# A weight stream with two sets of split halves instead of three, four landing buffers instead of two, another order of matmuls, and a gate chain moved by half a piece or one

## Chip, cores and metric

One NeuronCore of one Trainium2 chip runs the whole program. The metric is the device time of one execution in microseconds (us), as the median of several runs. TensorE is called PE here, VectorE DVE, ScalarE ACT, GpSimd POOL and SyncE SP.

## What is computed

The reference is two small language-model blocks in a row, in float32, on one sequence of 256 tokens with a model width of 2048. The first block has an HGRN2 mixer beside an RG-LRU mixer, then an mLSTM mixer, each followed by a gated per-layer embedding. The second block runs two layers, and each of them does this:

```python
h = rms_norm(x, attn_norm_g[l])
proj = h @ w_in[l]
y_ssd = ssd_mixer(z, xbc, dt_raw, ...)      # ends: rms_norm(y * silu(z))
y_mla = mla_mixer(q_a, kv_a, k_rope, ...)
x = x + concatenate([y_ssd, y_mla], axis=-1) @ w_out[l]
...
x = x + memory_cross_attention(rms_norm(x), rms_norm(mem), ...)
x = x + swiglu(rms_norm(x), w_gate[l], w_up[l], w_down[l])
```

Nearly all the work is the product of 256 tokens with some 600 MB of float32 weights, each weight used once.

## The kernel before

**Stream.** All weights are cut into 585 pieces of at most 128 partitions x 2048 columns (1 MB), numbered through the whole program. SP loads piece p into `raw[p % RAW]` (line 429) as soon as the low half of piece p - RAW is done. ACT copies it into a rounded high half `whi[p % SETS]` (`split_hi`, line 439), and DVE subtracts that from the raw piece to get the low half `wlo[p % SETS]` (`split_lo`, line 447). PE multiplies the piece with activations that are split into halves in the same way. Before the change RAW is 2 and SETS is 3.

**Order on the engines.** Each engine's program is written out by hand. In `act_gemm` and `dve_gemm` the step of piece p is: split piece p + SETS, which waits until PE has finished piece p; then `then(eng, p)`, the steps of other work that are put at p; and behind a chunk's last piece the evacuation of its PSUM banks. In `pe_gemm` PE waits for the low half of piece p, does its matmuls, tells `piece_done`, and runs its own steps put at p. A step at p - 0.5 runs on PE in the middle of piece p, and on ACT and DVE ahead of a gemm's first piece.

**Three forms of matmul.** In the form `fm` the weights are the stationary operand. A piece holds 8 blocks k of 256 columns, so 2 tiles of 128 columns. For each block k there are two matmuls with the high weights (line 536, 512 moving columns: both activation halves) and then two with the low weights (line 538, 256 moving columns). Each of the two tiles has its own PSUM bank. A chunk whose weights have one tile only (`rows`, width 80 or 16) runs this same code. In the forms `tm` (lines 528 to 530) and `tm1` (lines 520 to 522) the activations are stationary.

**Stages.** The gemms in order are hgrn, lru, e_out_a, e_out_b, ple0, gate0, mlstm, mlstm_gate, o_out, ple1, gate1, and for each layer l of the second block ssd, qk, z, va, out_a, out_b, xq, xkv, xo and three pairs of up and down (the FFN). The pieces of one layer from ssd on are counted by an index idx: ssd is idx 0 to 20, qk 21 to 25, z 26 to 33 (four chunks of two pieces), va 34 and 35, and out_a begins at 36. `layer_at(eng, l, idx, step)` puts a step there.

**The z gate.** When chunk j of z is evacuated, ACT takes silu of it (`z_gate`, line 1524), DVE multiplies the SSD output by it (`z_times`, line 1950), ACT squares the product (line 1528), and PE sums the squares over partitions with a matmul of ones (`square_sums`, line 1298). For each pair of chunks (g) follow the root on ACT (`z_roots`, line 1532), its reciprocal and the scaling on DVE (`z_norm`, lines 1954 and 1957), and the high and low halves (`z_high`, line 1538; `z_low`, line 1963). out_a needs these halves: the first group at k = 0, the second at k = 4. MLA attention steps (lines 1320, 2048 and others) begin at idx 34.

**Other steps named below.** `quad(j)` makes the halves of a quarter of the first activations (lines 2216 and 2314). `prep` at piece 6 computes constants on ACT and DVE. The RG-LRU steps stand at pieces 1, 3 and 5 of e_out_a. In ssd and mlstm, DVE runs four convolution taps for each chunk (lines 741 and 743). In the gates DVE's product and sum (lines 727 and 729) are followed by squares on ACT (line 560).

Of the kernel before, what the change touches and what calls it, by code (L numbers as in the profile page):

```python
# [33 lines left out]
EPS = 1e-6  # L34
RAW = 2
SETS = 3
NEG = -1e30
# [98 lines left out]
def build(nc, dram, out_ap):  # L136
    ctx = ExitStack()
    with ctx:
# [14 lines left out]
        raw = [sb(f"w_raw{i}", [P, 2048]) for i in range(RAW)]  # L153
        whi = [sb(f"w_hi{i}", [P, 2048], F32R) for i in range(SETS)]
        wlo = [sb(f"w_lo{i}", [P, 2048], F32R) for i in range(SETS)]
        other_half = sb("other_half", [P, 2, T])
# [252 lines left out]
        def sp_stream(sp):  # L409

            def x_part(j):
                sp.dma_start(x_raw[:, 4 * j:4 * j + 4, :], dram["xT"][:, 4 * j:4 * j + 4, :]).then_inc(S(f"xT_loaded{j}"), 16)

            def x_tokens():
                for t in range(NT):
                    sp.dma_start(res[:, t, :], dram["x"][0, t * P:t * P + P, :]).then_inc(S(f"x_loaded{t}"), 16)

            for name in cuts_of:
                for c in plans[name]:
                    for j in range(c.q):  # L420
                        p = c.p + j
                        if p < 4:
                            x_part(p)
                        if p == 4:
                            x_tokens()

                        wait(sp, S("lo_ready"), p - RAW + 1)
                        k, w = piece_shape[p]
                        sp.dma_start(raw[p % RAW][:, 0:k * w], dram[f"s_{name}"][p - first_piece[name], :, 0:k * w]
                                     ).then_inc(S(f"piece_landed{p % RAW}"), 16)  # L430

        def split_hi(act, p):
# [3 lines left out]
            wait(act, S(f"piece_landed{p % RAW}"), 16 * (p // RAW + 1))  # L436
            wait(act, S("piece_done"), p - SETS + 1)
            n_ = piece_shape[p][0] * piece_shape[p][1]
            act.activation(whi[p % SETS][:, 0:n_], raw[p % RAW][:, 0:n_], ACT.Copy).then_inc(S("hi_ready"), 1)  # L439

        def split_lo(dve, p):

            if p >= PIECES:
                return
            wait(dve, S("hi_ready"), p + 1)
            n_ = piece_shape[p][0] * piece_shape[p][1]
            dve.tensor_tensor(wlo[p % SETS][:, 0:n_], raw[p % RAW][:, 0:n_], whi[p % SETS][:, 0:n_].bitcast(F32),  # L447
                              ALU.subtract).then_inc(S("lo_ready"), 1)
# [40 lines left out]
        def pe_gemm(pe, name, feed=None, laid=None, xt=False):  # L489

            begin(pe, name, feed)
            for at, c in enumerate(plans[name]):
# [3 lines left out]
                for j in range(c.q):  # L496
                    p = c.p + j
                    wait(pe, S("lo_ready"), p + 1)
                    kn, w = piece_shape[p]
                    hi, lo = (v[p % SETS][:, 0:kn * w].rearrange("p (k n) -> p k n", n=w) for v in (whi, wlo))  # L500
                    for k in range(kn):
# [29 lines left out]
                        else:  # L531
                            x2 = both[c.src][:, kk, :, :].rearrange("p a t -> p (a t)")
                            tiles = [(slice(b * P, min(w, b * P + P)), base[0:min(P, w - b * P), b, :])
                                     for b in range((w + P - 1) // P)]
                            for f, o in tiles:
                                pe.matmul(o, hi[:, k, f], x2, start=first, stop=False, skip_group_check=True)  # L536
                            for f, o in tiles:
                                mm = pe.matmul(o[:, 0:T], lo[:, k, f], x2[:, 0:T], start=False, stop=last,  # L538
                                               skip_group_check=True)
# [23 lines left out]
        def act_gemm(act, name, feed=None):  # L563
            begin(act, name, feed)
            then(act, first_piece[name] - 0.5)
            for c in plans[name]:
                for j in range(c.q):
                    split_hi(act, c.p + j + SETS)
                    then(act, c.p + j)
# [181 lines left out]
        def dve_gemm(dve, name, feed=None):  # L751
# [4 lines left out]
            for c in plans[name]:  # L756
                for j in range(c.q):
                    if j == c.q - 1:
                        evac_early(dve, c)
                    split_lo(dve, c.p + j + SETS)  # L760
                    then(dve, c.p + j)
# [464 lines left out]
        def ssd_pe(pe, l):  # L1226
# [83 lines left out]
            for j in range(4):  # L1310
                layer_at(pe, l, 29 + 2 * j if j < 3 else 34.5, lambda j=j: square_sums(j))

# [166 lines left out]
        def ssd_act(act, l):  # L1479
# [71 lines left out]
            for j in range(4):  # L1551
                layer_at(act, l, 28 + 2 * j if j < 3 else 33.5, lambda j=j: z_gate(j))
            for g in range(2):
                layer_at(act, l, 31 + 3 * g, lambda g=g: z_roots(g))
                layer_at(act, l, 32 + 2 * g, lambda g=g: z_high(g))

# [298 lines left out]
        def ssd_dve(dve, l):  # L1855
# [123 lines left out]
            for j in range(4):  # L1979
                layer_at(dve, l, 28 + 2 * j if j < 3 else 33.5, lambda j=j: z_times(j))  # L1980
            for g in range(2):
                layer_at(dve, l, 31 + 3 * g, lambda g=g: z_norm(g))
                layer_at(dve, l, 32 + 2 * g, lambda g=g: z_low(g))

# [227 lines left out]
        def _(act):  # L2212
# [14 lines left out]
            quad(0)  # L2227
            for p in range(SETS):
                split_hi(act, p)
# [6 lines left out]

            act_gemm(act, "hgrn", {2: [squares], 3: [lambda: n(act, "fm_full")], 6: [prep]})
            handover(act, "hgrn")
# [68 lines left out]
        def _(dve):  # L2307
# [15 lines left out]
            quad(0)  # L2323
            for p in range(SETS):
                split_lo(dve, p)
# [5 lines left out]

            dve_gemm(dve, "hgrn", {2: [stats], 3: [lambda: row_dve(dve)], 6: [prep]})
            handover(dve, "hgrn")
# [162 lines left out]
```

## Time and profile before

| what | value |
|---|---|
| median of 3 runs | 3708.12 us (3707.8 to 3712.71) |
| the profiled execution's own time | 3708.12 us |
| its span, first to last instruction | 3706.3 us |
| PE matmul busy | 3527.0 us (95%) |
| PE weight load busy | 3004.3 us (81%) |
| DVE busy | 2114.4 us (57%) |
| ACT busy | 1703.5 us (46%) |
| DMA | 628.78 MB, mean 170 GB/s |
| mean granted TensorE clock | 0.982 of 2.4 GHz |

The profiled execution took the median's time, and 1.8 us of it lies outside the span. The durations of matmuls overlap each other, so a matmul's cost is read from the distance between the starts of two that follow each other, not from its duration.

### The profile page before, as it was taken

The page shows a single profiled execution, that of the slowest core. Times are in us where ns is not written, and L with a number is a line of the kernel's source. Part 1 is how long each engine was busy: PE and PEld are TensorE (multiplying, and loading weights), DVE is VectorE, ACT ScalarE, POOL GpSimd, SP SyncE. Part 2 cuts the span into 40 slices and gives each one's busy share as a digit, 9 for nine tenths or more (in the row PEclk, how much of TensorE's full clock was granted, in tenths as well). Part 3 has the DMA queues.
Part 4 walks back from the last instruction along what each step waited for, and adds up shares of the span by engine and source line. Part 5 has one row for each costly group of instructions (what it writes and reads, how often), then busy time and mean ns, then how long its engine had stood idle before and what let it go on. Part 6 is the DMA issues. An engine that isn't in the chain of part 4 may idle for free.

```text
span 3706.3 us, 43338 instructions
## 1 busy us (share of the span) xinstructions
PE 3527.0 (95%) x18526; PEld 3004.3 (81%) x18526; DVE 2114.4 (57%) x2180; ACT 1703.5 (46%) x1977; POOL 18.8 (1%) x34
## 2 busy tenths in 40 slices
PE   7997899999899998988999999999999799999999
PEld 6886778878777887877888888888888688888887
DVE  5467656644556766555555555567655555555454
ACT  5433454345544556444443434454745444344343
POOL 0000000000000000000000000000000000000000
PEclk9998999999999999999999999999999999999999
DMA  6544455554455433443555555554434355555554
GB/s 215 193 144 140 140 171 179 177 177 161 146 195 188 162 137 129 156 169 105 192 193 189 186 193 193 188 179 166 137 127 158 114 182 187 193 188 193 193 184 168
DMA packets 88240, 628.78 MB, mean 170 GB/s; under 512 B 9984, under 2 KB 10224, under 8 KB 13168
## 3 DMA queue, kind: packets, MB, share of 16 engines
q1 hardware_dynamic: 85104, 611.75, 48.7%
q0 software_dynamic: 2944, 14.26, 1.1%
q8 instruction: 146, 2.39, 0.3%
q14 instruction: 46, 0.38, 0.0%
HBM read 623.88 MB, written 2.10 MB: 169 GB/s over the span
## 4 chain that ended last, share of the span: by engine, by line
PE 85%; DVE 8%; ACT 4%; DMA 1%; issue 1%; DVEq 0%; POOL 0%; ACTq 0%; POOLq 0%
PE G L536 25%; PE G L528 13%; PE G L530 13%; PE G L529 13%; PE G L538 12%; DVE w_lo L447 3%; ACT w_hi L439 2%; PE M L796 1%; PE G L520 1%; PE G L521 1%; PE G L522 1%; PE M L1123 1%; PE M L1170 1%; PE M L1038 0%; DMA w_raw<-in_s_ssd 0%
## 5 line engine op out<-in xcount | busy, mean ns | idle before, releaser
L447 DVE TENSOR_TENSOR w_lo<-w_raw,w_hi 128x2048 fp32r<-128x2048 f32 (+1 forms) x585 | 1328.7, 2272 | 1338.2 <-ACT w_hi L439 1337.8
L439 ACT ACTIVATE w_hi<-w_raw 128x2048 fp32r<-128x2048 f32 (+1 forms) x585 | 1110.8, 1899 | 1723.8 <-PE G L538 826.7
L536 PE MATMUL G<-x_halves,w_hi 128*128 128x512 f32 x4256 | 1348.4, 398 | 26.4 <-DVE w_lo L447 14.7
L538 PEld LDWEIGHTS G<-x_halves,w_lo 128*128 128x128 f32 x4256 | 802.1, 188 | 188.9
L538 PE MATMUL G<-x_halves,w_lo 128*128 128x256 f32 x4256 | 841.9, 279 | 0.0
L528 PE MATMUL G<-w_hi,y_halves 128*128 128x512 f32 x1776 | 702.7, 396 | 40.1 <-DMA arena<-in_b_w_i 14.4
L530 PE MATMUL G<-w_hi,y_halves 128*128 128x512 f32 x1776 | 694.8, 391 | 0.0
L529 PE MATMUL G<-w_lo,y_halves 128*128 128x512 f32 x1776 | 694.7, 391 | 0.0
L536 PEld LDWEIGHTS G<-x_halves,w_hi 128*128 128x128 f32 x4256 | 652.1, 189 | 30.9 <-issue 14.7
L528 PEld LDWEIGHTS G<-w_hi,y_halves 128*128 128x128 f32 x1776 | 335.8, 189 | 112.7 <-issue 17.5
L530 PEld LDWEIGHTS G<-w_hi,y_halves 128*128 128x128 f32 x1776 | 335.5, 189 | 70.7
L529 PEld LDWEIGHTS G<-w_lo,y_halves 128*128 128x128 f32 x1776 | 336.0, 189 | 67.9
L528 PE MATMUL G<-w_hi,x_halves 128*128 128x512 f32 x448 | 175.7, 392 | 1.0 <-ACT arena L642 0.8
L530 PE MATMUL G<-w_hi,x_halves 128*128 128x512 f32 x448 | 174.5, 390 | 0.0
L529 PE MATMUL G<-w_lo,x_halves 128*128 128x512 f32 x448 | 174.3, 389 | 0.0
L528 PEld LDWEIGHTS G<-w_hi,x_halves 128*128 128x128 f32 x448 | 84.2, 188 | 18.9 <-ACT arena L642 1.2
L530 PEld LDWEIGHTS G<-w_hi,x_halves 128*128 128x128 f32 x448 | 84.1, 188 | 17.7
L529 PEld LDWEIGHTS G<-w_lo,x_halves 128*128 128x128 f32 x448 | 84.2, 188 | 16.9
L671 DVE TENSOR_TENSOR arena<-G,other_half 128x512 f32<-128x512 f32 x135 | 91.7, 679 | 7.5 <-ACT other_half L593 6.6
L536 PE MATMUL G<-y_halves,w_hi 128*128 128x512 f32 (+1 forms) x272 | 87.2, 400 | 0.0
L664 DVE TENSOR_TENSOR residual<-residual,G 128x1024 f32<-128x1024 f32 (+1 forms) x44 | 45.2, 1027 | 69.7 <-PE G L530 42.5
L593 ACT ACTIVATE other_half<-G 128x512 f32<-128x512 f32 (+2 forms) x143 | 82.1, 574 | 1.0 <-ACT ple_in L1571 0.8
(410 smaller groups left out, 2547.2 us busy)
## 6 DMA issues: line engine op xcount, KB each, us to landing
w_raw<-in_s_up SPq DMA_DIRECT2D x176, 1024.0 KB, 4.9
w_raw<-in_s_down SPq DMA_DIRECT2D x88, 1024.0 KB, 4.9
w_raw<-in_s_ssd SPq DMA_DIRECT2D x40, 1024.0 KB, 4.9
w_raw<-in_s_hgrn SPq DMA_DIRECT2D x32, 1024.0 KB, 4.9
w_raw<-in_s_gate SPq DMA_DIRECT2D x32, 1024.0 KB, 4.8
w_raw<-in_s_mlstm SPq DMA_DIRECT2D x32, 1024.0 KB, 4.8
w_raw<-in_s_mlstm_gate SPq DMA_DIRECT2D x32, 1024.0 KB, 4.9
w_raw<-in_s_lru SPq DMA_DIRECT2D x16, 1024.0 KB, 4.9
```

The source lines that it names most:

```text
L439: act.activation(whi[p % SETS][:, 0:n_], raw[p % RAW][:, 0:n_], ACT.Copy).then_inc(S("hi_ready"), 1)
L447: dve.tensor_tensor(wlo[p % SETS][:, 0:n_], raw[p % RAW][:, 0:n_], whi[p % SETS][:, 0:n_].bitcast(F32), ALU.subtract).then_inc(S("lo_ready ...
L520: pe.matmul(o, ah[:, kk, tok], hi[:, k, :], start=first and t == 0, stop=False, **kw)
L521: pe.matmul(o, ah[:, kk, tok], lo[:, k, :], start=False, stop=False, **kw)
L528: pe.matmul(o, ah[:, kk, tok], hi[:, k, :], start=first, stop=False)
L529: pe.matmul(o, ah[:, kk, tok], lo[:, k, :], start=False, stop=False)
L530: mm = pe.matmul(o, al[:, kk, tok], hi[:, k, :], start=False, stop=last)
L536: pe.matmul(o, hi[:, k, f], x2, start=first, stop=False, skip_group_check=True)
L538: mm = pe.matmul(o[:, 0:T], lo[:, k, f], x2[:, 0:T], start=False, stop=last, skip_group_check=True)
L593: act.activation(other_half[0:np_, 0:nb, :], bank_set(c)[0:np_, 0:nb, T:2 * T], ACT.Copy).then_inc(S("half_out"), 1)
L664: ins = dve.tensor_tensor(r, r, ps, ALU.add)
L671: dve.tensor_tensor(dst, bank_set(c)[0:np_, 0:nb, 0:T], other_half[0:np_, 0:nb, :], ALU.add).then_inc(S(f"set_free{c.c % 2}"), 1)
```

## The change

It does four things. `RAW` becomes 4. The sets of halves become 2 (each `SETS` is replaced, and each wait by its value for two sets), so that `split_hi` and `split_lo` in the step of piece p make piece p + 2. In the form `fm` the matmuls of a block run tile by tile: high, low, high, low. And the steps of the z gate are put at other indices. The start has one quad less ahead of the first gemm, as the loops over the first splits are one shorter.

```diff
-RAW = 2
-SETS = 3
+RAW = 4
...
-        whi = [sb(f"w_hi{i}", [P, 2048], F32R) for i in range(SETS)]
-        wlo = [sb(f"w_lo{i}", [P, 2048], F32R) for i in range(SETS)]
+        whi = [sb(f"w_hi{i}", [P, 2048], F32R) for i in range(2)]
+        wlo = [sb(f"w_lo{i}", [P, 2048], F32R) for i in range(2)]
...
-                        if p < 4:
+                        if p < RAW:
                             x_part(p)
-                        if p == 4:
+                        if p == RAW:
                             x_tokens()
...
-            wait(act, S("piece_done"), p - SETS + 1)
+            wait(act, S("piece_done"), p - 1)
...
-                            tiles = [(slice(b * P, min(w, b * P + P)), base[0:min(P, w - b * P), b, :])
-                                     for b in range((w + P - 1) // P)]
-                            for f, o in tiles:
+                            for b in range((w + P - 1) // P):
+                                f = slice(b * P, min(w, b * P + P))
+                                o = base[0:f.stop - f.start, b, :]
                                 pe.matmul(o, hi[:, k, f], x2, start=first, stop=False, skip_group_check=True)
-                            for f, o in tiles:
                                 mm = pe.matmul(o[:, 0:T], lo[:, k, f], x2[:, 0:T], start=False, stop=last,
                                                skip_group_check=True)
...
-                    split_hi(act, c.p + j + SETS)
+                    split_hi(act, c.p + j + 2)
...
-                    split_lo(dve, c.p + j + SETS)
+                    split_lo(dve, c.p + j + 2)
...
             for j in range(4):
-                layer_at(pe, l, 29 + 2 * j if j < 3 else 34.5, lambda j=j: square_sums(j))
+                layer_at(pe, l, 28 + 2 * j, lambda j=j: square_sums(j))
...
             for j in range(4):
-                layer_at(act, l, 28 + 2 * j if j < 3 else 33.5, lambda j=j: z_gate(j))
+                layer_at(act, l, 28 + 2 * j, lambda j=j: z_gate(j))
             for g in range(2):
-                layer_at(act, l, 31 + 3 * g, lambda g=g: z_roots(g))
-                layer_at(act, l, 32 + 2 * g, lambda g=g: z_high(g))
+                layer_at(act, l, 31 + 4 * g, lambda g=g: z_roots(g))
+                layer_at(act, l, 32 + 3 * g, lambda g=g: z_high(g))
...
             for j in range(4):
-                layer_at(dve, l, 28 + 2 * j if j < 3 else 33.5, lambda j=j: z_times(j))
+                layer_at(dve, l, 28 + 2 * j, lambda j=j: z_times(j))
             for g in range(2):
-                layer_at(dve, l, 31 + 3 * g, lambda g=g: z_norm(g))
-                layer_at(dve, l, 32 + 2 * g, lambda g=g: z_low(g))
+                layer_at(dve, l, 31 + 4 * g, lambda g=g: z_norm(g))
+                layer_at(dve, l, 32 + 3 * g, lambda g=g: z_low(g))
...
             quad(0)
-            for p in range(SETS):
+            for p in range(2):
                 split_hi(act, p)
                 quad(p + 1)
...
-            act_gemm(act, "hgrn", {2: [squares], 3: [lambda: n(act, "fm_full")], 6: [prep]})
+            act_gemm(act, "hgrn", {0: [lambda: quad(3)], 2: [squares], 3: [lambda: n(act, "fm_full")], 6: [prep]})
```

DVE's start and its call of `dve_gemm` for hgrn change as ACT's do, with `split_lo`.

## Rows read from the trace of the kernel before

**Rows 1.** The page: the chain that ended last, by engine.

```profile
PE 85%; DVE 8%; ACT 4%; DMA 1%; issue 1%; DVEq 0%; POOL 0%; ACTq 0%; POOLq 0%
```

**Rows 2.** Groups by line and form: count, busy us, mean ns, idle before them.

```profile
L536 PE MATMUL G<-x_halves,w_hi 128*128 128x512 f32 x4224 | 1337.2, 398 | 26.4 <-DVE w_lo L447 14.7 <-DVE arena L671 7.0 <-DVEq L781 4.4
L447 DVE TENSOR_TENSOR w_lo<-w_raw,w_hi 128x2048 fp32r<-128x2048 f32 x574 | 1315.7, 2292 | 1324.6 <-ACT w_hi L439 1324.2
L439 ACT ACTIVATE w_hi<-w_raw 128x2048 fp32r<-128x2048 f32 x574 | 1099.4, 1916 | 1691.6 <-PE G L538 822.0 <-PE G L530 748.3 <-PE G L522 33.8
```

**Rows 3.** Waits: us in total, times, longest.

```profile
ACT w_hi L439 <- PE G L538: 826.7, 254, 8.8
...
ACT w_hi L439 <- DMA w_raw<-in_s_ssd: 19.0, 6, 4.9
...
ACT w_hi L439 <- DMA w_raw<-in_s_up: 3.1, 1, 3.1
```

**Rows 4.** Timeline, an FFN up stage: start, duration, idle before.

```profile
3314.01 1.92 ACT L439 ACTIVATE w_hi<-w_raw 128x2048 fp32r<-128x2048 f32 x1 [3.14 <-PE G L538]
...
3315.96 2.29 DVE L447 TENSOR_TENSOR w_lo<-w_raw,w_hi 128x2048 fp32r<-128x2048 f32 x1 [2.68 <-ACT w_hi L439]
```

**Rows 5.** Timeline of PE: two-tile blocks, then the one-tile chunk of ssd1.

```profile
2300.29 0.62 PE L536 MATMUL G<-x_halves,w_hi 128*128 128x512 f32 x2
...
2305.86 0.62 PE L536 MATMUL G<-x_halves,w_hi 128*128 128x512 f32 x2
...
2521.49 0.40 PE L536 MATMUL G<-x_halves,w_hi 128*80 128x512 f32 x1
...
2526.71 0.40 PE L536 MATMUL G<-x_halves,w_hi 128*80 128x512 f32 x1
```

**Rows 6.** Timeline of ACT and PE in z0 and va0.

```profile
1400.73 1.92 ACT L439 ACTIVATE w_hi<-w_raw 128x2048 fp32r<-128x2048 f32 x1
...
1405.62 0.63 ACT L1528 ACTIVATE arena<-arena 128x512 f32<-128x512 f32 x1 [1.01 <-DVE arena L1950]
...
1406.39 1.10 PE L1298 MATMUL M<-arena,one 128*128 128x256 f32 x4 [0.18 <-ACT arena L1528]
...
1441.21 0.33 PE L1320 MATMUL M<-ident,arena 128*128 128x128 f32 x1 [2.68 <-DVEq L2043]
...
1455.93 0.48 PE L1320 MATMUL M<-ident,arena 128*128 128x128 f32 x1 [7.23 <-DVE arena L2048]
```

**Rows 7.** Around prep: timeline; then a stretch, its PEclk third from last.

```profile
82.34 2.29 DVE L447 TENSOR_TENSOR w_lo<-w_raw,w_hi 128x2048 fp32r<-128x2048 f32 x1 [4.25 <-ACT w_hi L439]
...
85.29 1.22 PE L536 MATMUL G<-x_halves,w_hi 128*128 128x512 f32 x2 [6.14 <-DVE arena L671]
...
93.93 1.92 ACT L439 ACTIVATE w_hi<-w_raw 128x2048 fp32r<-128x2048 f32 x1 [1.89 <-PE G L538]
...
86.00:91.00 5.00, 5.00 (x17) 4.23 (x16) 2.16 (x1) 1.99 (x2) 0.00 (x0) 0.50 0.85 285
```

**Rows 8.** Timeline of PE at the end of e_out_a and the start of e_out_b.

```profile
418.11 0.50 PE L528 MATMUL G<-w_hi,y_halves 128*128 128x512 f32 x1 [3.94 <-DVE w_lo L447]
...
435.09 0.79 PE L528 MATMUL G<-w_hi,y_halves 128*128 128x512 f32 x1 [9.60 <-DVE y_halves L1754]
```

**Rows 9.** Timeline of DVE and ACT in gate0.

```profile
531.51 4.67 DVE L447 TENSOR_TENSOR w_lo<-w_raw,w_hi 128x2048 fp32r<-128x2048 f32 x2 [3.21 <-ACT w_hi L439]
...
531.93 1.92 ACT L439 ACTIVATE w_hi<-w_raw 128x2048 fp32r<-128x2048 f32 x1 [0.45 <-PE G L530]
```

**Rows 10.** Timeline of DVE and ACT in mlstm, then in ssd0.

```profile
627.85 2.29 DVE L447 TENSOR_TENSOR w_lo<-w_raw,w_hi 128x2048 fp32r<-128x2048 f32 x1
...
629.61 1.92 ACT L439 ACTIVATE w_hi<-w_raw 128x2048 fp32r<-128x2048 f32 x1 [3.65 <-PE G L538]
...
1239.66 1.92 ACT L439 ACTIVATE w_hi<-w_raw 128x2048 fp32r<-128x2048 f32 x1 [5.01 <-PE G L538]
...
1246.36 2.28 DVE L447 TENSOR_TENSOR w_lo<-w_raw,w_hi 128x2048 fp32r<-128x2048 f32 x1
```

More of the change, by code:

```diff
@@ L436, in split_hi @@
             wait(act, S(f"piece_landed{p % RAW}"), 16 * (p // RAW + 1))
-            wait(act, S("piece_done"), p - SETS + 1)
+            wait(act, S("piece_done"), p - 1)
             n_ = piece_shape[p][0] * piece_shape[p][1]
-            act.activation(whi[p % SETS][:, 0:n_], raw[p % RAW][:, 0:n_], ACT.Copy).then_inc(S("hi_ready"), 1)
+            act.activation(whi[p % 2][:, 0:n_], raw[p % RAW][:, 0:n_], ACT.Copy).then_inc(S("hi_ready"), 1)
         def split_lo(dve, p):
@@ L446, in split_lo @@
             n_ = piece_shape[p][0] * piece_shape[p][1]
-            dve.tensor_tensor(wlo[p % SETS][:, 0:n_], raw[p % RAW][:, 0:n_], whi[p % SETS][:, 0:n_].bitcast(F32),
+            dve.tensor_tensor(wlo[p % 2][:, 0:n_], raw[p % RAW][:, 0:n_], whi[p % 2][:, 0:n_].bitcast(F32),
                               ALU.subtract).then_inc(S("lo_ready"), 1)
@@ L499, in pe_gemm @@
                     kn, w = piece_shape[p]
-                    hi, lo = (v[p % SETS][:, 0:kn * w].rearrange("p (k n) -> p k n", n=w) for v in (whi, wlo))
+                    hi, lo = (v[p % 2][:, 0:kn * w].rearrange("p (k n) -> p k n", n=w) for v in (whi, wlo))
                     for k in range(kn):
@@ L2323, in _ @@
             quad(0)
-            for p in range(SETS):
+            for p in range(2):
                 split_lo(dve, p)
@@ L2330, in prep @@
                 prep_dve(dve)
-            dve_gemm(dve, "hgrn", {2: [stats], 3: [lambda: row_dve(dve)], 6: [prep]})
+            dve_gemm(dve, "hgrn", {0: [lambda: quad(3)], 2: [stats], 3: [lambda: row_dve(dve)], 6: [prep]})
             handover(dve, "hgrn")
```

## The prediction

> **What bounds the kernel now.** I read the page first. The chain that ended last is PE for 85%, DVE for 8% and ACT for 4% [rows 1]: PE sets the time, and what it waits for is mostly DVE and ACT. So each part of the change is priced by the time it adds to or takes from PE's order of work.
>
> The groups by form come next [rows 2]. A split of a full piece costs 1.92 us on ACT and 2.29 us on DVE. The waits say when the splits run: ACT waited for PE 254 times at L439, 826.7 us in total [rows 3], so it is normally idle before PE ends a piece. Call the two splits that start at the end of piece s the pass of s. Before, it makes piece s + 3; afterwards it makes s + 2. The same work stands at the same place, but the result is due at the end of piece s + 1 instead of s + 2. In the FFN the pass runs from 3314.01 to 3315.96 + 2.29 = 3318.25, 4.24 us [rows 4]; with the semaphore ahead of it that is 4.3. Its new limit is one piece: eight blocks take 2305.86 - 2300.29 = 5.57 us [rows 5] (5.44 in the forms `tm`). Some 1.1 us of cover stay, so in the FFN and wherever ACT and DVE have little else to do, two sets cost nothing. They cost something wherever the pass ends more than a piece after its start.
>
> **RAW from 2 to 4.** ACT waited for weight DMAs in eight stages, 84.9 us in all; the first and last of these rows are 19.0 and 3.1 us [rows 3]. Four buffers remove most of that. I count 0 for it: before, two ready pieces (11 us of PE work) lay in front of each such wait, and where PE does wait it is named otherwise (below). The DMAs keep their order, and only run further ahead. A gain is excluded on the path itself, but I leave such waits out of the passes priced here.
>
> **Stalls from two sets, place by place.**
> - Start. `quad(3)` now stands behind the split of piece 2, which waits for the end of piece 0. In the second half of piece 1 PE then waits for two splits and two quads more: hi 1.9, lo 2.3, quad on DVE 1.7 give 6.0 us from the end of piece 0, where half a piece covers 2.8. I take 2.8 (0 to 4).
> - prep. The pass before it ended at 82.34 + 2.29 = 84.63, and PE began piece 10 at 85.29 after 6.14 us of waiting [rows 7]. That pass now makes piece 9, which PE wants one piece earlier: piece 9 starts at 84.6 and piece 10 at 90.2. 5 us (3 to 6).
> - RG-LRU. PE waited 3.94 us for a low half at 418.11; that wait moves one piece ahead and grows, but PE then waited again until 435.09 for L1754 [rows 8]. Behind L1754 DVE must now make the low half of e_out_b's first piece: one L447 more, 2.3 us (2 to 5).
> - Gates. Squares on ACT wait for DVE's sum, and the pass behind them starts late. The first of the two splits in the row of 531.51 ends at 533.8, the piece ended at 531.9 [rows 9]: 1.9 late, of which 0.5 was a DMA wait. Four chunks in two gates: 8 x 1.4 = 11 (6 to 15).
> - Convolution chunks of mlstm and ssd1. DVE's taps push the split: 627.85 + 2.29 = 630.14 against a piece end of 629.6 [rows 10], 0.6 late. 14 chunks: 8 us (4 to 10); two or three single ones elsewhere 2.
> - ssd0, where the first taps are saved up. The pass of the piece that ended at 1239.66 finished at 1246.36 + 2.28 = 1248.64, due at 1239.66 + 5.57 = 1245.2 [rows 10]: 3.4 late. The following chunk's taps leave about 2 us more: 5.5 (4 to 12).
>
> Sum: 2.8 + 5 + 2.3 + 11 + 10 + 5.5 = 37 us (23 to 52).
>
> **The z gate, chunks 0 to 2.** ACT's `z_gate(j)` still stands behind the pass of idx 28 + 2j. In the row of chunk 0 the piece ended at 1400.7, and the square ended at 1405.62 + 0.63 = 1406.25; PE's sums stood one piece later and began at 1406.39, after 0.18 us of waiting [rows 6]. Now they stand directly behind the piece that ACT also waits for. So PE waits from 1400.7 to 1406.3, 5.6 us, with nothing to do: the matmuls of the next piece are queued behind `square_sums` in PE's order. Less the old wait, that is 5.5 us, three times in each of two layers: 33 us.
>
> An idle PE also loses clock. After the 6.14 us of waiting at prep the granted clock was 0.50 from 86 to 91, that is 1.2 GHz, and the piece took 93.93 - 85.29 = 8.6 instead of 5.57 us [rows 7]: 3.0 lost. After 3.94 us a piece of 5.44 took 435.09 - 9.60 - 418.11 = 7.4: 1.9 lost [rows 8]. I take 2.4 for a wait of 5.6: 6 x 2.4 = 14 us (11 to 18).
>
> **Chunk 3 and the norm of its group.** Its gate moves from ahead of va to behind va's first pass, and PE's sums to the end of idx 34. There PE waited 2.68 us anyhow for the MLA keys, and 7.23 us at the next step, for DVE's copy behind `z_low` [rows 6]. Now it waits about 8 us at the first and hardly at the second; but root, norm and both halves of the group move to idx 35, and out_a wants them at k = 4. Pass 4.3, root with its table 1.8, reciprocal and product 3, halves 3.3, partly side by side, put them about 10 us behind the end of idx 35, where PE's attention step and half a piece cover 6 or 7. What is gained at 1455.93 is lost in out_a. I take 2.5 us a layer: 5 (-4 to 12).
>
> z in all: 33 + 14 + 5 = 52 us (40 to 62).
>
> **Order of the matmuls.** The one-tile chunk already runs high, low, high, low. Its 15 pairs took 2526.71 - 2521.49 = 5.22, 0.348 us each; a two-tile block took 5.57 / 8 = 0.696, which is two such pairs [rows 5]. I take 0. Its weights are only 80 columns wide, though, so a full weight load in the alternating order is not shown. There are 4224 / 2 = 2112 blocks on x [rows 2] and 128 in mlstm; each ns in a block is 2.2 us. Timeline starts are rounded to 10 ns, so I allow -2 to +10 ns: -5 to +22 us.
>
> [...]
>
> **Sum.** 37 + 52 + 0 = 89 us on the profiled execution, 3708.1 us, which is also the median: 3797 us, 2.4% slower.
>
> **Rivals.**
> - A, the order is dearer: a low matmul straight behind the high one on the same bank, with a full load, costs 10 to 25 ns a block. For it: 46 ns a block above the time of the columns alone are paid already. Against: [rows 5]. 3797 + 22 to 55 = 3819 to 3852. Chance 0.10.
> - B, two sets suffice: PE's own z waits give ACT and DVE time, and passes shorten without DMA waits, so the first term shrinks to 10 or less: 3770. Against: of the six places only ssd0 is near z, and the lateness of the gates is ACT's and DVE's own chain. Chance 0.08. The Trainium skill (Trainium Kernel Development and Optimization, Best Practices) advises double buffering to overlap DMA with compute; by it this term would be 0 and the time 3760. The FFN's rows agree with it, those of the gates do not [rows 4, 9].
> - C, a bubble at each piece: passes lengthen past 5.4 us in the FFN as well. A lateness of 0.6, as in mlstm, at half of 585 pieces gives +175: 3972. Against: 1.1 us of cover [rows 4]. Chance 0.02.
> - D, not slower: the alternating order frees the load path, and a block comes down towards its columns alone, 1536 / 2.4 = 640 ns. Place: the 2240 blocks. At the floor 56 x 2.24 = 125 us less, 3672; it decides from 40 ns a block on. Against: [rows 5] show no such gain without any load worth naming. Chance 0.02.
> - The z waits do not come (ACT gets ahead of PE): then 3750. ACT's pass waits for the same piece as PE, so this needs a chain of under 5.6 us that the rows do not allow. Chance 0.03.
>
> The forecast has 0.75. Both terms' bounds and the order's reach from 3766 to 3844; rival A and B fall mostly into that. Range 3758 to 3842. What a measurement here can tell from no change is about 0.2%, 7 us. Slower holds all but D and a little of the unforeseen: 0.95; same 0.02; faster 0.03.
>
> **What would show it.** In the profile after: waits of PE L1298 for ACT L1528 near 33 us plus chunk 3, each 5 to 6 us, with a lower granted clock behind; PE waiting for L447 at gates, mlstm, ssd and prep, 20 to 40 us in all; no such wait in up and down; ACT's DMA waits nearly gone; L536 blocks still 0.70 us apart. The forecast is wrong if the blocks differ from 0.696 by over 10 ns, or if the FFN shows waits for L447.

## The result, and the profile after

The changed kernel takes 3808.76 us (median of 4 runs, 3805.93 to 3813.15) against 3709.27 us (4 runs, 3707.8 to 3712.71) for the kernel before on the same chip: a ratio of 1.027, 95% interval 1.0255 to 1.0286. It is slower by 99.5 us. The forecast was 3797 us, 2.4% slower, with a range of 3758 to 3842: the direction and the range hold, and the point is 12 us low.

Line numbers moved a little: split_hi is L438 now, split_lo L446, the matmuls of fm L535 and L536, of tm L527 to L529, of tm1 L519 to L521, ACT's square L1526 and PE's sums L1296. The profiled execution took 3805.6 us, its span is 3803.8 us, and the granted clock's mean is 0.974 (0.982 before).

The page, the chain that ended last, answers to [rows 1]:

```profile
PE 82%; DVE 10%; ACT 5%; issue 2%; DMA 1%; DVEq 0%; SPq 0%; POOL 0%; ACTq 0%
```

PE fell from 85% to 82%, and DVE and ACT took up most of its share: more of the end's chain is waiting for them. Next the groups by line and form, which answer to [rows 2]: count, busy, mean ns, idle before them.

```profile
L535 PE MATMUL G<-x_halves,w_hi 128*128 128x512 f32 x4224 | 1511.4, 402 | 41.8 <-DVE w_lo L446 33.9 <-DVEq L779 4.4 <-DVE x_halves L2312 3.4
L446 DVE TENSOR_TENSOR w_lo<-w_raw,w_hi 128x2048 fp32r<-128x2048 f32 x574 | 1315.6, 2292 | 1425.6 <-ACT w_hi L438 1425.3
...
L438 ACT ACTIVATE w_hi<-w_raw 128x2048 fp32r<-128x2048 f32 x574 | 1099.5, 1916 | 1783.0 <-PE G L536 922.0 <-PE G L529 831.2 <-PE G L521 28.5
```

The splits cost what they did, 2292 and 1916 ns; nothing got dearer by itself. (The busy time of L535 is no cost: in the new order each matmul is a group of its own, where two were merged before.) What changed is who waits. The waits of the whole trace: us in total, times, longest.

```profile
PE M L1296 <- ACT arena L1526: 50.0, 8, 7.5
...
PE G L535 <- DVE w_lo L446: 35.6, 10, 14.5
...
PE G L527 <- DVE w_lo L446: 24.1, 13, 9.5
...
PE G L519 <- DVE y_halves L1961: 9.9, 2, 5.0
...
ACT w_hi L438 <- DMA w_raw<-in_s_hgrn: 1.4, 1, 1.4
```

PE's sums of squares wait 50.0 us for ACT in eight places (2.4 us in six before). PE waits for low halves 59.7 us, of which 14.5 is the program's first one, as before; the other 45.2 were 3.9. ACT's waits for weight DMAs are down from 84.9 to 1.4 us. What that is worth by itself this run does not show, as everything else changed with it (see e4).

The timeline of the changed kernel, z and va of the first layer and the start of out_a, answers to [rows 6]: start, duration, then in brackets the idle time before and who ended it.

```profile
1429.74 1.91 ACT L438 ACTIVATE w_hi<-w_raw 128x2048 fp32r<-128x2048 f32 x1 [0.23 <-PE G L536]
...
1434.61 0.63 ACT L1526 ACTIVATE arena<-arena 128x512 f32<-128x512 f32 x1 [1.02 <-DVE arena L1948]
...
1435.39 2.05 PE L1296 MATMUL M<-arena,one 128*128 128x256 f32 x4 [5.74 <-ACT arena L1526]
...
1456.52 2.07 PE L1296 MATMUL M<-arena,one 128*128 128x256 f32 x4 [6.16 <-ACT arena L1526]
...
1478.60 0.79 PE L1296 MATMUL M<-arena,one 128*128 128x256 f32 x1 [7.37 <-ACT arena L1526]
...
1497.97 0.79 PE L1296 MATMUL M<-arena,one 128*128 128x256 f32 x1 [5.65 <-ACT arena L1526]
...
1518.41 0.58 PE L519 MATMUL G<-w_hi,y_halves 128*128 128x256 f32 x1 [4.96 <-DVE y_halves L1961]
```

This is the chain that the prediction worked out: PE ends a piece at 1429.7, ACT's split stands ahead of the gate, the square ends at 1435.24, and PE stood still for 5.74 us. The four waits of the layer are chunks 0 to 3; the last row is out_a waiting for the second group's low half. Around the first of them, by stretch (length, then busy time and count for PE, PE's loads, DVE, ACT and POOL; then the granted clock, DMA share and GB/s):

```profile
1424.00:1429.66 5.66, 5.64 (x32) 4.61 (x31) 2.41 (x2) 5.18 (x18) 0.00 (x0) 1.00 0.43 138
1429.66:1435.39 5.73, 0.00 (x1) 0.03 (x1) 4.97 (x5) 4.60 (x6) 0.00 (x0) 0.89 0.52 183
1435.39:1441.00 5.61, 5.61 (x16) 4.67 (x17) 0.32 (x1) 1.02 (x8) 0.00 (x0) 0.51 0.42 166
1441.00:1444.70 3.70, 3.70 (x23) 3.24 (x22) 0.00 (x0) 0.00 (x0) 0.00 (x0) 1.00 0.01 4
```

Behind the wait the granted clock is 0.51, so 1.2 GHz nearly throughout, and PE issues 16 matmuls in 5.61 us, the first four of them the sums, where it issued 32 in 5.66 before the wait.

The timeline of PE elsewhere answers to [rows 7, 8, 9, 10]: these are the places where two sets bite, in hgrn, e_out_a, e_out_b, gate0 and ssd0.

```profile
86.33 0.80 PE L535 MATMUL G<-x_halves,w_hi 128*128 128x512 f32 x1 [11.17 <-DVE w_lo L446]
...
423.39 0.77 PE L527 MATMUL G<-w_hi,y_halves 128*128 128x512 f32 x1 [9.47 <-DVE w_lo L446]
...
442.57 0.76 PE L527 MATMUL G<-w_hi,y_halves 128*128 128x512 f32 x1 [6.26 <-DVE w_lo L446]
...
541.76 0.50 PE L527 MATMUL G<-w_hi,x_halves 128*128 128x512 f32 x1 [0.64 <-DVE w_lo L446]
...
1249.26 0.47 PE L535 MATMUL G<-x_halves,w_hi 128*128 128x512 f32 x1 [1.50 <-DVE w_lo L446]
...
1271.19 0.80 PE L535 MATMUL G<-x_halves,w_hi 128*128 128x512 f32 x1 [4.31 <-DVE w_lo L446]
```

At prep PE waits 11.17 us where it waited 6.14. At the RG-LRU 3.94 became 9.47, and the wait for L1754 behind it, 9.60, is now one of 6.26 for a low half: the first pays part of the second.

In the FFN (timeline again, answering to [rows 4, 5]) there is no such wait, but the piece is longer:

```profile
1816.86 0.40 PE L535 MATMUL G<-x_halves,w_hi 128*128 128x512 f32 x1
...
1822.52 0.40 PE L535 MATMUL G<-x_halves,w_hi 128*128 128x512 f32 x1
...
3402.45 1.92 ACT L438 ACTIVATE w_hi<-w_raw 128x2048 fp32r<-128x2048 f32 x1 [3.25 <-PE G L536]
...
3404.40 2.29 DVE L446 TENSOR_TENSOR w_lo<-w_raw,w_hi 128x2048 fp32r<-128x2048 f32 x1 [2.04 <-ACT w_hi L438]
```

The pass takes 3404.40 + 2.29 - 3402.45 = 4.24 us, as before, and ACT still waits 3.25 us for PE. But the 16 high matmuls of a piece, so eight blocks, take 1822.52 - 1816.86 = 5.66 us instead of 5.57.

Where the time went, by stage. Each figure is the length of the stages in that kernel's trace less their length before, in us, a stage being counted from the end of the last piece ahead of it to the end of its own last piece. One execution each; columns e1 to e3 are experiments below. A stage that an edit leaves alone still moves by up to 3 us from trace to trace: ssd0 is 2.3 to 2.8 us longer in e5, e7 and e8 than before, and the second layer's out_a is 2.6 shorter in e1. So a single figure of that size proves little. The six up stages are steady to 0.1 us.

| stages | change | e1 order | e2 two sets | e3 z gate |
|---|---|---|---|---|
| hgrn (start and prep) | 5.8 | 1.3 | 5.2 | 1.4 |
| lru, e_out | 2.1 | -0.2 | 2.7 | 1.6 |
| ple, gates | 5.4 | 0.7 | 5.4 | 0.1 |
| mlstm, mlstm_gate, o_out | 7.2 | 0.4 | 7.0 | 0.2 |
| ssd0 and ssd1 | 11.3 | 2.4 | 11.2 | -0.3 |
| z, both layers | 52.0 | 0.6 | 0.0 | 50.9 |
| va and out_a, both layers | 0.1 | -0.7 | -2.7 | 1.1 |
| FFN up, six stages | 13.6 | 13.6 | 0.0 | 0.0 |
| everything else | 0.1 | 0.1 | 0.0 | 0.0 |
| sum | 97.5 | 18.1 | 28.9 | 55.1 |

### The profile page after: what moved, and what is told of

Its sections match the earlier page's. It is cut to its first block, busy times and chain, and to the rows that moved or that the text cites. A ratio compares the mean times of both kernels' runs of the same rounds, so it can differ in the third digit from the quotient of the medians.

```text
span 3803.8 us, 43339 instructions
## 1 busy us (share of the span) xinstructions
PE 3562.6 (94%) x18526; PEld 3022.3 (79%) x18526; DVE 2114.1 (56%) x2180; ACT 1704.2 (45%) x1977; POOL 18.8 (0%) x34
## 4 chain that ended last, share of the span: by engine, by line
PE 82%; DVE 10%; ACT 5%; issue 2%; DMA 1%; DVEq 0%; SPq 0%; POOL 0%; ACTq 0%
PE G L535 24%; PE G L536 12%; PE G L527 12%; PE G L529 12%; PE G L528 12%; DVE w_lo L446 4%; ACT w_hi L438 3%; DVE arena L741 1%; PE G L519 1%; PE G L520 1%; PE G L521 1%; PE M L794 1%; PE M L1121 1%; DMA w_raw<-in_s_hgrn 0%; PE M L1168 0%
## 5 line engine op out<-in xcount | busy, mean ns | idle before, releaser
L446 DVE TENSOR_TENSOR w_lo<-w_raw,w_hi 128x2048 fp32r<-128x2048 f32 (+1 forms) x585 | 1328.7, 2271 | 1435.7 <-ACT w_hi L438 1435.4
L438 ACT ACTIVATE w_hi<-w_raw 128x2048 fp32r<-128x2048 f32 (+1 forms) x585 | 1111.0, 1899 | 1812.1 <-PE G L536 932.2
L535 PE MATMUL G<-x_halves,w_hi 128*128 128x512 f32 x4256 | 1522.6, 402 | 41.9 <-DVE w_lo L446 33.9
L536 PE MATMUL G<-x_halves,w_lo 128*128 128x256 f32 x4256 | 1199.9, 282 | 0.0
L535 PEld LDWEIGHTS G<-x_halves,w_hi 128*128 128x128 f32 x4256 | 806.3, 189 | 243.7 <-issue 21.5
L536 PEld LDWEIGHTS G<-x_halves,w_lo 128*128 128x128 f32 x4256 | 810.2, 190 | 0.8
L527 PE MATMUL G<-w_hi,y_halves 128*128 128x512 f32 x1776 | 702.2, 395 | 48.0 <-DVE w_lo L446 21.1
L529 PE MATMUL G<-w_hi,y_halves 128*128 128x512 f32 x1776 | 694.1, 391 | 0.0
L527 PEld LDWEIGHTS G<-w_hi,y_halves 128*128 128x128 f32 x1776 | 335.6, 189 | 123.1 <-issue 34.0
L529 PEld LDWEIGHTS G<-w_hi,y_halves 128*128 128x128 f32 x1776 | 335.4, 189 | 70.9
L527 PE MATMUL G<-w_hi,x_halves 128*128 128x512 f32 x448 | 176.2, 393 | 4.3 <-DVE w_lo L446 2.9
L529 PE MATMUL G<-w_hi,x_halves 128*128 128x512 f32 x448 | 174.5, 389 | 0.0
L527 PEld LDWEIGHTS G<-w_hi,x_halves 128*128 128x128 f32 x448 | 84.2, 188 | 23.5 <-DVE w_lo L446 4.1
L535 PE MATMUL G<-y_halves,w_hi 128*128 128x512 f32 (+1 forms) x272 | 97.9, 403 | 1.7 <-DVE w_lo L446 1.7
L529 PEld LDWEIGHTS G<-w_hi,x_halves 128*128 128x128 f32 x448 | 84.1, 188 | 17.7
L519 PE MATMUL G<-w_hi,y_halves 128*128 128x256 f32 x256 | 75.8, 296 | 9.9 <-DVE y_halves L1961 9.9
```

Source lines behind the costliest of these rows:

```text
L438: act.activation(whi[p % 2][:, 0:n_], raw[p % RAW][:, 0:n_], ACT.Copy).then_inc(S("hi_ready"), 1)
L446: dve.tensor_tensor(wlo[p % 2][:, 0:n_], raw[p % RAW][:, 0:n_], whi[p % 2][:, 0:n_].bitcast(F32), ALU.subtract).then_inc(S("lo_ready"), 1)
L519: pe.matmul(o, ah[:, kk, tok], hi[:, k, :], start=first and t == 0, stop=False, **kw)
L527: pe.matmul(o, ah[:, kk, tok], hi[:, k, :], start=first, stop=False)
L529: mm = pe.matmul(o, al[:, kk, tok], hi[:, k, :], start=False, stop=last)
```

## The experiments

Eleven kernels ran, each with the kernel before beside it on the same chip; the medians are of 4 runs (e3, e4, e5), 5 (e1, e2, e6, e11) or 10 and 11 (the others). e1 to e4 shared a before of 3709.43 us, e5 to e8 one of 3711.13, e9 to e11 one of 3708.61. The three groups ran on three chips, so across groups only the differences from the kernel before are compared.

### e1: the order of the matmuls alone

```diff
-                            for f, o in tiles:
+                            for b in range((w + P - 1) // P):
+                                f = slice(b * P, min(w, b * P + P))
+                                o = base[0:f.stop - f.start, b, :]
                                 pe.matmul(o, hi[:, k, f], x2, ...)
-                            for f, o in tiles:
                                 mm = pe.matmul(o[:, 0:T], lo[:, k, f], ...)
```

> The kernel before with the matmul order alone (high, low, high, low in a block). The trace of the changed kernel has pieces of the form fm at 5.65 us in the FFN's up stages (5.57 before) and at 5.55 in lru. Theory (the order itself moves the block): the same two levels show here, up pieces at 5.65, and the time rises by about 14 us (176 up pieces x 0.077, the rest cancels): 3723, ratio 1.004. Rival (the blocks are slower because two sets and four landing buffers lie elsewhere in SBUF, or because the splits now run beside other matmuls): pieces stay at 5.57 here and the ratio is 1.000. No PE wait for a split is added under either.

Measured 3724.52 us (3720.91 to 3727.78), ratio 1.0038 (1.0024 to 1.0052): +15.1. Two pieces of an up stage in its trace start 1771.49 - 1765.83 = 5.66 us apart, as in the changed kernel:

```profile
1765.83 0.40 PE L536 MATMUL G<-x_halves,w_hi 128*128 128x512 f32 x1
...
1771.49 0.40 PE L536 MATMUL G<-x_halves,w_hi 128*128 128x512 f32 x1
```

So the long block belongs to the order by itself, with three sets and two landing buffers. My 0 for this term was wrong: 176 up pieces at 0.08 us are 13.6 us of it (table).

### e2: two sets and four landing buffers alone

```diff
-RAW = 2
-SETS = 3
+RAW = 4
+SETS = 2
...
-            act_gemm(act, "hgrn", {2: [squares], ...
+            act_gemm(act, "hgrn", {0: [lambda: quad(3)], 2: [squares], ...
```

DVE's call changes as ACT's does.

> The kernel before with two sets of halves and four landing buffers alone, order and z gate as before. Theory (the parts add up): +32 us, 3741, ratio 1.0085; PE waits for the low half at the places named in the prediction, 0 in up and down, up pieces 5.57. Rival (the slower blocks come with the buffers): +46 us, ratio 1.0125, up pieces 5.65. Second rival (passes that were late only because of weight DMAs): under +20.

Measured 3738.45 us (3736.52 to 3742.2), ratio 1.0078 (1.0065 to 1.009): +29.0. Its waits show the low halves as late as in the changed kernel, and those stages lie in its column of the table where the changed kernel has them, FFN 0.0:

```profile
PE G L536 <- DVE w_lo L447: 37.3, 11, 14.8
...
PE G L528 <- DVE w_lo L447: 23.9, 13, 9.5
...
PE G L528 <- ACT arena L642: 4.0, 4, 1.1
```

### e3: the z gate's new places alone

```diff
-                layer_at(pe, l, 29 + 2 * j if j < 3 else 34.5, ...
+                layer_at(pe, l, 28 + 2 * j, ...
...
-                layer_at(act, l, 28 + 2 * j if j < 3 else 33.5, ...
+                layer_at(act, l, 28 + 2 * j, ...
-                layer_at(act, l, 31 + 3 * g, ... z_roots)
-                layer_at(act, l, 32 + 2 * g, ... z_high)
+                layer_at(act, l, 31 + 4 * g, ... z_roots)
+                layer_at(act, l, 32 + 3 * g, ... z_high)
```

DVE's indices change in the same way.

> The kernel before with the z gate's new indices alone. Theory: +52 us, 3761, ratio 1.014; the z stage is longer by 26 us in each layer, PE waits of 5 to 7 us for the squares with a granted clock of 0.50 behind each. Rival (part of this stretch is the splits' lateness that falls together with the z waits): +40 or less here, as three sets hide it.

Measured 3762.65 us (3761.4 to 3763.36), ratio 1.0142 (1.0128 to 1.0155): +53.2. Its waits:

```profile
PE M L1298 <- ACT arena L1528: 50.2, 8, 7.5
```

That is the changed kernel's 50.0, with three sets. Two sets don't lengthen this wait and are not needed for it. e1, e2 and e3 add up to 15.1 + 29.0 + 53.2 = 97.3 against 99.5: the parts are independent within what is measured.

### e4: two sets with the two old landing buffers

The edit is that of e2 with RAW left at 2.

> Two sets of halves with two landing buffers, all else as before. Prediction's step that four landing buffers are worth 0: then this is within 3 us of the kernel with two sets and four buffers, 3741. Rival: with two sets, a pass has one piece of cover only, so its DMA waits (84.9 us in all before) now reach PE, and this is 10 to 60 us slower than that kernel: 3750 to 3800.

Measured 3741.42 us (3739.23 to 3742.06), ratio 1.0084 (1.007 to 1.0098): +32.0, 3 us above e2, and the 10 to 60 us of the rival are out. Whether four buffers save even 3 us with two sets is not shown: the intervals of e2 and e4 overlap, and in the traces the difference is 2.2 us, all of it in hgrn (+7.6 instead of +5.2), a stage that differs by -1.6 to +1.4 in e3 and e5, which don't touch it.

### e5: only PE's sums of chunks 0 to 2 early

```diff
-                layer_at(pe, l, 29 + 2 * j if j < 3 else 34.5, ...
+                layer_at(pe, l, 28 + 2 * j if j < 3 else 34.5, ...
```

> The kernel before with one thing moved: PE's square_sums of z chunks 0 to 2 stand one piece earlier (idx 28, 30, 32), all of ACT's and DVE's steps and chunk 3 as before. Theory (PE's own place in the order is the whole cost of the three chunks): six waits of 5.5 to 6 us plus the clock behind them, the z stage longer by 25 us in each layer, +50 us, 3760; what is left to the kernel with the whole z change (3762.65) is chunk 3, 2 to 3 us. Rival (ACT's and DVE's new places carry part): under +40.

Measured 3754.32 us (3751.2 to 3755.4), ratio 1.0119 (1.0105 to 1.0133): +43.2. The timeline of PE in the first layer, chunk 2 and then the MLA step:

```profile
1451.43 2.07 PE L1298 MATMUL M<-arena,one 128*128 128x256 f32 x4 [7.46 <-ACT arena L1528]
...
1465.39 0.33 PE L1320 MATMUL M<-ident,arena 128*128 128x128 f32 x1 [0.16 <-DVEq L2043]
```

The total lies between the 50 of the theory and the 40 of the rival. z by itself grows by 51.6 us in both layers, as the theory had it, but va and out_a give 6.6 back: while PE stood in z, DVE caught up with the MLA keys, and the 2.68 us wait at L1320 [rows 6] is 0.16 here. So three early sums cost about 43 to 47, and the new places of chunk 3 the rest up to e3, 53.2 - 43.2 = 10 by the medians, 55.1 - 46.7 = 8 by the whole traces and 52.0 - 45.0 = 7 by z, va and out_a alone. The 2 to 3 expected for chunk 3 was too low.

### e6: the same sums half a piece early

The edit is that of e5 with 28.5 + 2j.

> As the kernel with the early sums, but half a piece later (idx 28.5, 30.5, 32.5), so that PE works 2.8 us before it waits. [...] Rival (each wait costs its clock whatever its length, 2.8 us per wait as in z0 of the changed kernel): +33, 3743.

Measured 3738.05 us (3736.75 to 3742.1), ratio 1.0078 (1.0066 to 1.0091): +26.9. Six waits of 2.8 us would be 17 by themselves, and 33 with 2.8 us of clock for each. The timeline of PE:

```profile
1409.86 2.04 PE L1298 MATMUL M<-arena,one 128*128 128x256 f32 x4 [2.97 <-ACT arena L1528]
...
1427.11 2.07 PE L1298 MATMUL M<-arena,one 128*128 128x256 f32 x4 [3.45 <-ACT arena L1528]
...
1445.51 2.07 PE L1298 MATMUL M<-arena,one 128*128 128x256 f32 x4 [4.67 <-ACT arena L1528]
```

And by stretch, at the first and the last of the three:

```profile
1406.89:1409.86 2.97, 0.00 (x1) 0.03 (x1) 2.97 (x3) 1.94 (x5) 0.00 (x0) 0.97 0.38 69
1409.86:1413.20 3.34, 3.34 (x9) 2.78 (x10) 0.33 (x1) 1.02 (x8) 0.00 (x0) 0.52 0.66 277
...
1445.51:1452.20 6.69, 6.69 (x23) 5.63 (x24) 1.67 (x4) 4.16 (x13) 0.00 (x0) 0.62 0.37 145
```

The waits are shorter by the half piece, as the chain demands: 2.97 instead of 5.74 us. But a wait of 3 us still takes the clock to 0.52 for 3.34 us, a loss of 0.48 x 3.34 = 1.6 us. z grows by 34.3 us in both layers: 2 x (11.1 - 1.2) = 20 is waiting and 14 is clock, 2.4 us for each of the six waits. So in z the case with clock for each wait holds, and the total is lower because va and out_a give 6.1 back, as in e5.

### e7: prep cut in three

This one leaves the change: the kernel before with prep's steps at pieces 6, 8 and 10 instead of all at 6.

```diff
-            act_gemm(act, "hgrn", {..., 6: [prep]})
+            act_gemm(act, "hgrn", {..., 6: [prep_first], 8: [lambda: next(prep)], 10: [lambda: next(prep)]})
```

> A version meant to be faster than before: prep is cut in three (bounds, log1p, rotary tables) at pieces 6, 8 and 10. Theory (prep blocks ACT and DVE for 16 us in one go, and PE waited 6.1 us for it and lost 3.0 us of clock in the next piece): both vanish with three sets, -9 us, 3700, ratio 0.9975. Rival (the parts push the evacuations of the chunks, each a little): -3 or less.

Measured 3702.54 us (11 runs, 3700.74 to 3707.68), ratio 0.9978 (0.9969 to 0.9987): 8.6 us faster than the kernel before, and the fastest kernel here. Around pieces 8 to 10 PE waits no more; in the timeline its next idle row behind the one at 45.51 is

```profile
45.51 1.22 PE L854 MATMUL M<-diag,one 128*128 128x128 f32 x4 [5.92 <-DVE diag L892]
...
104.30 0.73 PE L536 MATMUL G<-x_halves,w_hi 128*128 128x512 f32 x2 [0.64 <-DVE arena L671]
```

So the wait of 6.14 us at 85.29 and the 3 us of clock behind it [rows 7] were the price of one long step in ACT's and DVE's order, and it can be had back by cutting the step. hgrn is 6.0 us shorter in this trace; the wait for L892 ahead of it is 2.5 us longer than before, as it is by 1.6 in e3, which leaves it alone.

### e8: the two low matmuls in the other order

```diff
-                            for f, o in tiles:
+                            for f, o in reversed(tiles):
                                 mm = pe.matmul(o[:, 0:T], lo[:, k, f], ...)
```

So a block is high 0, high 1, low 1, low 0: a low matmul follows the high one of its own bank, but the sizes follow each other as before.

> The kernel before with the two low matmuls of a block swapped: high 0, high 1, low 1, low 0. The sequence of sizes stays, the sequence of banks becomes 0 1 1 0. Theory A (the 706 ns block of the alternating order comes from how the sizes 512 and 256 follow each other): up pieces stay at 5.57, time 3709. Theory B (it comes from two matmuls in a row on one bank): high 1 and low 1 are such a pair, also low 0 and the next high 0, pieces go to 5.6 or more, +8 to +15 us.

Measured 3709.96 us (11 runs, 3700.27 to 3712.11), ratio 0.9999 (0.9991 to 1.0008): no change. The timeline of two pieces of an up stage has 1769.62 - 1764.04 = 5.58 us:

```profile
1764.04 0.63 PE L536 MATMUL G<-x_halves,w_hi 128*128 128x512 f32 x2
...
1769.62 0.62 PE L536 MATMUL G<-x_halves,w_hi 128*128 128x512 f32 x2
```

That speaks against the mechanism of rival A: a low matmul straight behind the high one of its bank occurs once in a block here and twice in e1, and the block costs nothing more. What e1 changed besides is the sequence of sizes.

### e9 and e10: runs of four and of eight equal sizes

```diff
                             for f, o in tiles:
                                 pe.matmul(o, hi[:, k, f], x2, ...)
-                            for f, o in tiles:
-                                mm = pe.matmul(o[:, 0:T], lo[:, k, f], x2[:, 0:T], ...)
+                                lows.append((o, lo[:, k, f], x2, last))
+                            if k % 2 == 1 or k == kn - 1:
+                                for o, wl, xx, end in lows:
+                                    mm = pe.matmul(o[:, 0:T], wl, xx[:, 0:T], ...)
+                                lows.clear()
```

In e10 the condition is k in (kn // 2 - 1, kn - 1).

> The kernel before with one edit: in the form fm the low matmuls of two blocks k are put behind the four high ones, so the order is four of 512 columns, then four of 256, where it was two and two. The amount of work is the same. Theory A, a block's time above its columns (693 to 707 ns against 640) comes from the places where the size of the moving operand changes: in the kernel before there are two such changes a block, here one, so a block falls from 697 to about 668 ns, an up piece of eight blocks from 5.57 to 5.35 us, and 2240 blocks give 64 us less, about 3646. Theory B, the excess belongs to each matmul (13 ns each, as a 512-column matmul of the forms tm costs 5.44 us / 24 = 227 ns where its columns alone take 213) and the order only adds a few ns at some places: a block stays at 692 to 700 ns, an up piece at 5.54 to 5.60 us, and the time lies within 3696 to 3716. I hold B for likelier, since the forms tm show the same excess without any change of size.

> The kernel before with one edit: in the form fm all low matmuls of half a piece (four blocks) are put behind the high ones, eight of 512 columns and then eight of 256. Theory A (the excess comes from changes of size, four times fewer here): a block near 654 ns, an up piece at 5.23 us, 2240 blocks give 96 us less, about 3614. Theory B (13 ns with each matmul): an up piece at 5.54 to 5.60 us, 3696 to 3716. A third case, C: eight low matmuls in a row need a full weight load every 107 ns, and where a load takes longer than that, runs of low matmuls get dearer: a low one at 120 to 130 ns or more, an up piece at 5.65 us or more, over 3724; then the piece here is dearer than with four in a row.

Measured for e9 3719.54 us (10 runs, 3713.15 to 3722.91), ratio 1.0027 (1.0018 to 1.0036); for e10 3710.96 us (11 runs, 3708.68 to 3712.99), ratio 1.0005 (0.9996 to 1.0014). Two pieces of an up stage, first e9, then e10:

```profile
1760.46 1.09 PE L537 MATMUL G<-x_halves,w_hi 128*128 128x512 f32 x4
...
1766.08 1.09 PE L537 MATMUL G<-x_halves,w_hi 128*128 128x512 f32 x4
```

```profile
1761.27 1.55 PE L537 MATMUL G<-x_halves,w_hi 128*128 128x512 f32 x6
...
1766.85 1.55 PE L537 MATMUL G<-x_halves,w_hi 128*128 128x512 f32 x6
```

5.62 and 5.58 us. Theory A, a price on each change of size, wanted 5.35 and 5.23 and falls; e10 fits theory B. e9 lies 4 us above B's band: its piece, 5.62, is just outside 5.54 to 5.60. The third case of e10, dearer low matmuls in a long row, wanted 5.65 or more, and more than e9, and is out too. What is left is the reading of theory B, not shown by itself: most of the excess over the time of the columns alone (8 x 640 ns = 5.12 us) goes with each matmul, and the sequence moves a piece within 5.55 to 5.66 us. Rival D, a gain from another order, has 0.02 us a piece for it at most in the five sequences tried.

### e11: the changed kernel with the old order of matmuls

The edit is that of e1, backwards, on the changed kernel.

> The changed kernel with the order of matmuls set back to high, high, low, low; two sets of halves, four landing buffers and the z gate as in the change. If the three parts add up, as e1 (+15.1), e2 (+29.0) and e3 (+53.2) suggest, this is 3709.3 + 29.0 + 53.2 = 3791.5 us, 17 under the changed kernel, and up pieces take 5.57 us again. If the order mattered only together with two sets (for example because a low matmul behind its high one asks for the low half earlier in each piece), the time would differ from 3791 by 5 us or more: up to 3808 if the order cost nothing here.

Measured 3794.71 us (3788.33 to 3794.96), ratio 1.023 (1.0216 to 1.0244): +86.1, where e2 and e3 give 82.2. Its 3794.7 us lie 3.2 above the 3791.5 expected, under the bound of 5, and the up stages are as long as in the kernel before, to 0.1 us. The order costs the changed kernel 99.5 - 86.1 = 13.4 us, as it cost the kernel before 15.1.

## Why the prediction came out as it did

**What bounds the kernel, and rival B.** Two sets cost nothing in the FFN (0.0 us over six up stages in e2), as the 1.1 us of cover said, and 29.0 us elsewhere, as the passes there said. Rival B's 10 or less is out: in hgrn, gates, mlstm and ssd a third set had paid 29 us. The Trainium skill (Trainium Kernel Development and Optimization, Best Practices) advises double buffering to overlap DMA with compute. The landing buffers are what overlaps with DMA, and two of them were there before; the sets of halves lie between ACT, DVE and PE, and for those two sufficed in the FFN (0.0 us in e2) and not elsewhere (29.0).

**Stalls from two sets: 37 forecast, 29 measured.** The bounds of the prediction's six terms add up to 21 and 54, not 23 and 52; that changes nothing here. Place by place, from the stage lengths of e2: start and prep 7.8 forecast, 5.2 measured, although in the changed kernel both waits came at their size (6.14 became 11.17 at prep, and PE waits 3.4 us for `quad(3)` at the start where it waited 0.2), so part of this is not accounted for; RG-LRU 2.3 and 2.7, where the larger wait in e_out_a (+5.3 in the changed kernel) was paid back by 3.0 in e_out_b, as the prediction said; conv chunks of mlstm and ssd1 with the single ones 10, measured 7.0 + 2.8; ssd0 5.5, measured 8.4 against a range of 4 to 12. The term that was mis-sized is the gates: 11 forecast, 5.4 measured. The two gates did grow by 4.4 us each, but the ple stages ahead of them shrank by 1.3 and 2.2, which I had not looked for: PE's waits for L642 there went from 6.8 us in the trace of before to 4.0 (last row of e2). I read this as late work that was waited for anyhow and just moved. va and out_a are 2.7 shorter in e2, but 2.6 of that is the second layer's out_a, which is as much shorter in e1 with three sets, so it is no gift of the two sets. PE's waits for low halves, 45.2 us in the changed kernel, are a little over the 20 to 40 that the prediction named.

**RAW: 0 forecast.** No run has four landing buffers with three sets, so that ACT's 84.9 us of DMA waits were off the path before is argued and not shown. With two sets they are worth 3 us at most by the medians (e4 against e2), too little to tell from nothing.

**z gate, chunks 0 to 2: 47 forecast (33 + 14).** The mechanism is shown by e3 and e5: one line, PE's sums moved up by a piece, gives 43.2. In the traces of e3, e5 and the changed kernel z grows by 50.9 to 52.0 us in both layers, more than 47, since the second and third waits are 6.16 and 7.37 us and not 5.6, and since the sums themselves run at half clock (2.05 us instead of 1.10). Against that stand 6.6 us that come back in va and out_a in e5.

**Chunk 3 and its norm: 5 forecast, 7 to 10 measured** (e3 less e5), within its range of -4 to 12. PE's wait for the sums of chunk 3 is 5.65 us, and the late half of the group costs 4.96 in out_a. z in all: 52 forecast, 53.2 measured in e3. That it came so close is in part luck: z itself was under-priced, and what came back in va and out_a was not in the sum.

**Clock: 2.4 us for each wait of 5 to 6.** In z0, 26.6 us of growth less 19.3 - 1.2 of added waiting, less 0.3 for the order (z0 of e1), leaves 8.2 for three waits: 2.7 each.

**Order of the matmuls: 0 forecast, 15.1 measured** (e1; 13.4 in e11), inside the bound of -5 to +22. This is the step that failed. I had judged by one-tile pairs with 80 columns of weights at 0.348 us, and took two of them for a block. With full tiles the same sequence runs at 5.66 / 8 = 0.7075 us in the FFN. The prediction's text named this very gap, a full load that no row showed, and then took 0, near the low end of its allowance, for no better reason than that row. It had named a block more than 10 ns off 0.696 as a sign of being wrong: the two starts above give 11 ns, the length of the up stages (13.6 us over 1408 blocks) 10, so the sign is just reached. That is also the lowest price of rival A, whose 3819 is 10 us above the measured time; e8 speaks against A's mechanism, and its "46 ns a block above the time of the columns alone" should be 696 - 640 = 56. The Trainium skill (TensorE: Matmul & The Clock Gate, Back-to-back issue gap) gives N / 2.4 + 2.5 ns as the gap of an isolated matmul, and says that in a stream of weight loads and matmuls both of them set the spacing. Four isolated gaps make 650 ns a block, an estimate from that page; the rows have 696 for the old order, 707 for the new, 702 for e9 and 698 for e10. The trace agrees with the page that the isolated gap is not the spacing of this stream.

**The sum.** Splits 29.0, z 53.2 and order 15.1 make 97.3 where the forecast had 37 + 52 + 0 = 89. The errors of the first and the last term have opposite signs, and 8.3 us remain; the changed kernel lies 2.2 above the sum of its parts, and its before 1.2 above the time that the forecast started from. Together these are the 11.8 us between 3797 and 3808.8.

**What stays open.** Why the sequence shifts the block by some ns is not known; e8 speaks against the banks, and e9 and e10 exclude a price on each change of size. Why ssd0 costs 8.4 rather than 5.5 was not taken apart; a difference of 2.3 to 2.8 in this stage comes up in e5, e7 and e8 too, which leave it alone. Four landing buffers with three sets did not run. A set count of two for the stages that don't mind and three for the others was not tried.

## What to carry to other kernels

Price a move of a step in a hand-written order by the engine that waits with nothing else queued: a sum of ones put one piece too early cost 43 us in six places, none of it extra work. Count the work between an operand's maker and its user in pieces, and give a third buffer where the makers' pass, with everything else standing in it, exceeds one piece. A cut in a long step is worth trying too: it gave 8.6 us with three sets (e7); whether it would stand in for the third set was not tried. And do not take the time of a matmul sequence from a narrower shape: 10 ns on the 1408 blocks of the up stages was 13.6 of the 15 us.

## What the runs showed of the hardware that I had not expected

- The same alternating order of full tiles has two levels. In the up stages the eight blocks take 5.66 us; in lru, in the same kernel, they take 281.02 - 275.47 = 5.55 us (timeline of PE in the changed kernel, below), less than the old order's 5.57. A level holds over several pieces, and one stage can have both: ssd0 of e1 has four pieces of 5.55 us in a row, then one of 7.93 and six of 5.65. What sets the level is not known.

```profile
275.47 0.40 PE L535 MATMUL G<-x_halves,w_hi 128*128 128x512 f32 x1
...
281.02 0.40 PE L535 MATMUL G<-x_halves,w_hi 128*128 128x512 f32 x1
```

- Short waits can cost clock as well: behind 2.97 us of standing still the granted clock was 0.52 over the next 3.34 us (e6), and behind 5.74 us it was 0.51 over 5.61 us. A wait that is merely halved kept most of its price in clock: 14 us of z's growth in e6 against 2 x 8.2 = 16 in the changed kernel. But not every short wait pays: behind the 2.68 us at 1441.21 [rows 6] the granted clock of the kernel before was 1.00 over the next 3.40 us, by stretch:

```profile
1441.20:1444.60 3.40, 3.39 (x19) 2.95 (x20) 2.08 (x3) 1.14 (x2) 0.00 (x0) 1.00 0.70 282
```

- A wait of PE is not lost for the others: 6.6 of 51.6 us came back in later stages (e5), where PE had been waiting for them.
